# Strassen's seven products in the first feed-forward block of a block kernel on eight cores

## What was changed

For the tiles from the fifth on, the weights [gate; up] (two halves of the 1024 input features) and the normalised h (the same two halves, by the two token parts) are multiplied as 2x2 blocks by Strassen's seven products (in Winograd's form) in place of eight. Each product is 4 x 3 matmuls of 352 columns. The sums of the weights (3 instructions for each tile) are made on VectorE from the raw load, and the seven blocks are split; the seven forms of h (`form`) are made once, during the first chunk, whose four tiles stay as they were; the products are put together by seven instructions of 352 columns for each tile. Weights go in granules of 128x512, through a ring of 10; there are two staging places of 7 granules for raw loads. The chunks become 4, 4, 3, 3, 4, 4. The first two or three down tiles of a chunk do all but the chunk's last feature tile first. The first weight load comes in four pieces, ordered with x; the first tile is computed in the order of the k tiles; the sum of squares at the start goes from GpSimd to VectorE. After the first block there are 3 raw slots, then 5, 6 and 9 (`EXTRA_SLOTS`), in places of buffers that are no longer used (`late_raw`, `later_raw`, `last_raw`), before 4 throughout.

The core of the diff (the order of instructions on SyncE, TensorE, ScalarE and VectorE, in that order):

```diff
-CHUNKS = (6, 6, 5, 5)
+CHUNKS = (4, 4, 3, 3, 4, 4)
+PLAIN = CHUNKS[0]
 FIRST_TILE = tuple(sum(CHUNKS[:c]) for c in range(len(CHUNKS)))
+GRANULE = 512
+RING = 10
+STAGE = 7
...
-N_RAW = 4
-N_W = 5
+N_RAW = 3
+N_W = RING // 2
+EXTRA_FROM = ((S_V[0][3] + N_W) // 2 + N_RAW, (S_CONV + N_W) // 2 + N_RAW + 2, (S_WO + N_W) // 2 + N_RAW + 3)
+EXTRA_SLOTS = ((3, 4), (5,), (6, 7, 8))
...
+        raw = alloc("raw", [P, 2 * STAGE, GRANULE])
+        w_hi = alloc("w_hi", [P, RING, GRANULE], F32R)
+        w_lo = alloc("w_lo", [P, RING, GRANULE], F32R)
...
+            t_hi = alloc("t_hi", [P, 3, 4, PART], F32R, model)
+            t_lo = alloc("t_lo", [P, 3, 4, PART], F32R, model)
...
+            for i in range(4):
+                sp.dma_start(flat(staged(0, 3 + i, 1)), w_slabs[0][:, i * GRANULE:(i + 1) * GRANULE]).then_inc(
+                    first_landed[i] if i < 3 else load_landed[0], 16)
+                d = 2 * i + 1
                 sp.dma_start(x_t[:, d], x_in[d]).then_inc(x_loaded[d], 16)
...
+                if LOADS[d][1] == STAGE:
+                    if d == D_TILE[PLAIN]:
+                        sp.wait_ge(form_ready, FORM_T4 + 1)
+                    elif d == D_TILE[PLAIN] + 1:
+                        sp.wait_ge(form_ready, FORM_B22 + 1)
+                    sp.dma_start(flat(staged(d, 1, 1)), w_slabs[d][:, 0:GRANULE]).then_inc(load_landed[d % 2], 16)
+                    sp.dma_start(flat(staged(d, 4, 3)), w_slabs[d][:, GRANULE:4 * GRANULE]).then_inc(load_landed[d % 2], 16)
+                else:
+                    sp.dma_start(flat(staged(d, 3, 4)), w_slabs[d]).then_inc(load_landed[d % 2], 16)
...
+            for k in range(KT):
+                g = k // 2
+                pe.wait_ge(granule_split, g + 1)
+                pe.wait_ge(prep_rounded, k + 1)
+                for part, start in ((w_hi, k == 0), (w_lo, False)):
+                    for w in range(2):
+                        for h in range(2):
+                            pe.matmul(pair(B_TILE[0] + 2 * w)[:, h], part[:, g, cols(2 * w + k % 2)],
+                                      h_hi[:, k, cols(h, PART)], start=start, stop=False)
+                pe.wait_ge(prep_ready, k + 1)
+                for w, done in enumerate((gate_ready, up_ready)):
+                    for h in range(2):
+                        end = pe.matmul(pair(B_TILE[0] + 2 * w)[:, h], w_hi[:, g, cols(2 * w + k % 2)],
+                                        h_lo[:, k, cols(h, PART)], start=False, stop=k == KT - 1)
+                    if k == KT - 1:
                         end.then_inc(done, 1)
-            statistics(0, lambda h: pair(2)[:, h]).then_inc(mean_ready, 1)
-            u = 3
+            statistics(0, lambda h: pair(B_TILE[0] + 4)[:, h]).then_inc(mean_ready, 1)
...
+            def product(dst, g, n, start, stop):
+                pe.wait_ge(granule_split, g + 1)
+                pe.wait_ge(form_ready, n + 1)
+                m_hi, m_lo = form_hi(n), form_lo(n)
+                for k in range(4):
+                    hi, lo = w_hi[:, g % RING, cols(k)], w_lo[:, g % RING, cols(k)]
+                    at = pe.matmul(dst, hi, m_hi[:, k], start=start and k == 0, stop=False)
+                    if k == 0:
+                        at.then_inc(granule_used, 1)
+                    pe.matmul(dst, hi, m_lo[:, k], start=False, stop=False)
+                    end = pe.matmul(dst, lo, m_hi[:, k], start=False, stop=stop and k == 3)
+                end.then_inc(product_ready, 1)
+            def seven_products(i):
+                g, b, n = G_TILE[i], B_TILE[i], i - PLAIN
+                wait_bank(b)
+                product(part_bank(b), g, FORM_T2, True, True)
+                wait_bank(b + 1)
+                product(part_bank(b + 1), g + 1, FORM_B11, True, True)
+                wait_bank(b + 2)
+                product(part_bank(b + 2), g + 2, FORM_T3, True, True)
+                wait_bank(b + 3)
+                product(part_bank(b + 3), g + 3, FORM_T1, True, True)
+                wait_bank(b + 4)
+                product(part_bank(b + 4), g + 4, FORM_T4, True, True)
+                pe.wait_ge(p1_kept, n + 1)
+                product(part_bank(b + 1), g + 5, FORM_B21, True, True)
+                pe.wait_ge(t5_made, n + 1)
+                product(part_bank(b + 3), g + 6, FORM_B22, True, True)
+            def early(n):
+                return 3 if n == 3 else 2
...
+                for j in range(early(n)):
+                    down_part(c, j, 0, n - 1)
+                for j in range(early(n)):
+                    down_part(c, j, n - 1, n)
+                for j in range(early(n), KT):
...
+                for i in range(max(PLAIN, FIRST_TILE[c]), FIRST_TILE[c] + n):
+                    if i > FIRST_TILE[c]:
+                        second_gate(i - 1)
+                    split_to(G_TILE[i] + STAGE + 2)
...
+                    act.wait_ge(product_ready, 7 * (i - PLAIN) + 2)
+                    act.wait_ge(hid_made, i)
+                    a.activation(gbuf[:, first_part], part_bank(B_TILE[i] + 1), ACT.Copy).then_inc(p1_kept, 1)
+                    split_to(G_TILE[i] + STAGE + 6)
+                    split_to(G_TILE[i] + STAGE + 7)
+                    act.wait_ge(first_gate, i - PLAIN + 1)
+                    a.activation(gbuf[:, first_part], gbuf[:, first_part], ACT.Silu).then_inc(first_act, 1)
...
+            def normalise(dst, k0, n, part):
+                for k in range(n):
+                    v.scalar_tensor_tensor(dst[:, k], x_t[:, k0 + k, part], vec[:, V_NORM1 + k0 + k:V_NORM1 + k0 + k + 1],
+                                           rstd[:, part], ALU.mult, ALU.mult).then_inc(normed, 1)
+            def rest_of_form(n):
+                dve.wait_ge(form_rounded, n + 1)
+                v.tensor_tensor(form_lo(n), form_temp(n), form_hi(n).bitcast(F32), ALU.subtract).then_inc(form_ready, 1)
...
+            def first_sums(i):
+                d = D_TILE[i]
+                dve.wait_ge(load_landed[d % 2], LANDED[d])
+                at = STAGE * (d % 2)
+                v.tensor_tensor(staged(d, 2, 2), raw[:, at + 1:at + 5:3, :],
+                                staged(d, 6, 1).broadcast_to([P, 2, GRANULE]), ALU.add).then_inc(sums_made, 1)
+            def second_sum(i):
+                d = D_TILE[i]
+                dve.wait_ge(sums_made, 3 * (i - PLAIN) + 1)
+                v.tensor_tensor(staged(d, 0, 1), staged(d, 3, 1), staged(d, 1, 1), ALU.add).then_inc(sums_made, 1)
+            def third_sum(i):
+                d = D_TILE[i]
+                dve.wait_ge(sums_made, 3 * (i - PLAIN) + 2)
+                v.tensor_tensor(staged(d, 6, 1), staged(d, 0, 1), staged(d, 5, 1), ALU.add).then_inc(sums_made, 1)
+            def second_gate(i):
+                n, b = i - PLAIN, B_TILE[i]
+                dve.wait_ge(product_ready, 7 * n + 7)
+                dve.wait_ge(t5_made, n + 1)
+                v.tensor_tensor(gbuf[:, second_part], part_bank(b + 3), gbuf[:, second_part], ALU.add).then_inc(w_made, 1)
+            def make_hidden(i):
+                n = i - PLAIN
+                dve.wait_ge(c21_made, n + 1)
+                dve.wait_ge(first_act, n + 1)
+                dve.wait_ge(second_act, n + 1)
+                v.tensor_tensor(hid, hid, gbuf, ALU.mult).then_inc(hid_made, 1)
...
+                for i in range(max(PLAIN, FIRST_TILE[c]), FIRST_TILE[c] + n):
+                    g, b, u = G_TILE[i], B_TILE[i], i - PLAIN
+                    later = i + 2 if i + 2 < FIRST_TILE[c] + n else None
+                    if i > FIRST_TILE[c]:
+                        second_gate(i - 1)
+                    split_to(g + STAGE)
+                    if i > FIRST_TILE[c]:
+                        make_hidden(i - 1)
+                    split_to(g + STAGE + 2)
+                    dve.wait_ge(p1_kept, u + 1)
+                    v.tensor_tensor(half_sum[:, 0], part_bank(b), gbuf[:, first_part], ALU.subtract).then_inc(u2_made, 1)
+                    if i > FIRST_TILE[c]:
+                        rest_of_hidden1(i - 1, i - 1 - FIRST_TILE[c])
+                    split_to(g + STAGE + 4)
+                    dve.wait_ge(product_ready, 7 * u + 3)
+                    dve.wait_ge(u2_made, u + 1)
+                    v.tensor_tensor(half_sum[:, 1], half_sum[:, 0], part_bank(b + 2), ALU.add).then_inc(u3_made, 1)
+                    split_to(g + STAGE + 6)
+                    dve.wait_ge(product_ready, 7 * u + 4)
+                    dve.wait_ge(u3_made, u + 1)
+                    v.tensor_tensor(hid[:, second_part], half_sum[:, 1], part_bank(b + 3), ALU.subtract).then_inc(c22_made, 1)
+                    v.tensor_tensor(gbuf[:, second_part], part_bank(b + 3), half_sum[:, 0],
+                                    ALU.subtract).then_inc(t5_made, 1)
+                    if later is not None:
+                        first_sums(later)
+                    dve.wait_ge(product_ready, 7 * u + 5)
```

(134 more changed lines are left out.)

424 lines of the change are left out of this document (298 added, 126 removed).

## What the kernel has to compute

```python
for l in range(DEPTH):                       # DEPTH = 1
    x = x + 0.5 * swiglu_ffn(rmsnorm(x, ffn1_norm[l]), ffn1_w_gate[l], ffn1_w_up[l], ffn1_w_down[l])
    h = rmsnorm(x, mix_norm[l])
    proj = h @ w_in[l]
    ...                                      # causal depthwise convolution branch, dilated attention branch
    mixed = jax.nn.sigmoid(g_conv) * y_conv + jax.nn.sigmoid(g_attn) * y_attn
    x = x + mixed @ w_o[l]
    x = x + 0.5 * swiglu_ffn(rmsnorm(x, ffn2_norm[l]), ffn2_w_gate[l], ffn2_w_up[l], ffn2_w_down[l])
return rmsnorm(x, final_norm)

def swiglu_ffn(h, w_gate, w_up, w_down):
    return (jax.nn.silu(h @ w_gate) * (h @ w_up)) @ w_down
```

## Where the time went without the edit

| what | value |
|---|---|
| time, median of 3 runs | 907.33 us (906.91 to 907.45) |
| span of the profiled execution | 905.9 us |
| the eight cores | 901.6 to 905.9 us, mean granted clock 0.997 to 0.999 |
| TensorE matmul busy (PE) | 875.3 us, 97%, 5140 instructions |
| VectorE busy (DVE) | 532.6 us, 59% |
| ScalarE busy (ACT) | 345.7 us, 38% |
| GpSimd busy (POOL) | 55.3 us, 6% |
| DMA | 121.0 MB, mean 134 GB/s |
| chain that ended last | PE 79%, DMA 8%, DVE 7%, ACT 3% |

### Profiler output for the unedited kernel

One profiled execution on the slowest core, in us unless ns is written; L12 is line 12 of the kernel. 1 busy time (PEld: TensorE's weight loads), 2 busy tenths in 40 slices (PEclk: granted clock), 3 DMA queues, 4 the chain that ended last, 5 costly groups with the idle time before them and its releaser, 6 DMA issues.

```text
span 905.9 us, 12150 instructions; the slowest of 8 cores (901.6 to 905.9 us)
## 1 busy us (share of the span) xinstructions
PE 875.3 (97%) x5140; PEld 819.9 (91%) x5140; DVE 532.6 (59%) x729; ACT 345.7 (38%) x414; POOL 55.3 (6%) x43
## 2 busy tenths in 40 slices
PE   3999999999999999999999999999999999899996
PEld 2999999999999999999999989988897788887775
DVE  3853333333333333333334966977999986988786
ACT  5532211222211221112212334355224578686775
POOL 3300000000000000000000422100000003100000
PEclk9999999999999999999999999999999999999999
DMA  8630122211122202231121232448243356899993
GB/s 237 211 105 36 70 77 89 80 40 66 47 93 93 59 30 76 65 122 59 30 76 48 93 140 94 152 174 279 94 140 105 128 186 209 287 307 319 343 343 143
DMA packets 18918, 121.01 MB, mean 134 GB/s; under 512 B 2224, under 2 KB 2480, under 8 KB 6320
## 3 DMA queue, kind: packets, MB, share of 16 engines
q1 hardware_dynamic: 17856, 117.75, 38.6%
q10 hardware_dynamic: 864, 1.95, 0.7%
q0 software_dynamic: 144, 0.52, 0.2%
HBM read 119.70 MB, written 0.52 MB: 133 GB/s over the span
## 4 chain that ended last, share of the span: by engine, by line
PE 79%; DMA 8%; DVE 7%; ACT 3%; issue 2%; POOL 1%; SPq 0%; ACTq 0%; DVEq 0%
PE ps L427 18%; PE ps L429 18%; PE ps L431 18%; PE ps L397 7%; PE ps L398 7%; PE ps L399 7%; DMA raw<-w_slabs 6%; DVE w_lo L1110 5%; DMA x_t<-x_in 2%; ACT w_hi L863 1%; POOL y L377 1%; PE ps L615 1%; DVE h_lo L1124 1%; DVE denom L1248 0%; PE ps L439 0%
## 5 line engine op out<-in xcount | busy, mean ns | idle before, releaser
L1110 DVE TENSOR_TENSOR w_lo<-raw,w_hi 128x1024 fp32r<-128x1024 f32 (+2 forms) x230 | 279.5, 1233 | 60.5 <-ACT w_hi L863 58.4
L863 ACT ACTIVATE w_hi<-raw 128x1024 fp32r<-128x1024 f32 (+2 forms) x230 | 230.3, 1016 | 216.7 <-PE ps L427 104.0
L427 PE MATMUL ps<-h_hi,w_hi 128*128 128x352 f32 x704 | 228.2, 325 | 16.0 <-DVE h_lo L1124 16.0
L429 PE MATMUL ps<-h_lo,w_hi 128*128 128x352 f32 x704 | 227.5, 324 | 0.0
L431 PE MATMUL ps<-h_hi,w_lo 128*128 128x352 f32 x704 | 170.5, 324 | 0.0
L427 PEld LDWEIGHTS ps<-h_hi,w_hi 128*128 128x128 f32 x704 | 132.7, 189 | 17.9 <-issue 13.0
L429 PEld LDWEIGHTS ps<-h_lo,w_hi 128*128 128x128 f32 x704 | 133.1, 189 | 0.1
L431 PEld LDWEIGHTS ps<-h_hi,w_lo 128*128 128x128 f32 x704 | 123.3, 189 | 0.0
L429 PE MATMUL ps<-f_lo,w_hi 128*128 128x352 f32 x352 | 113.2, 322 | 0.0
L427 PE MATMUL ps<-f_hi,w_hi 128*128 128x352 f32 x352 | 113.0, 322 | 0.0
L431 PE MATMUL ps<-f_hi,w_lo 128*128 128x352 f32 x352 | 84.9, 323 | 0.0
(11 more groups left out here) (160 smaller groups left out, 1027.2 us busy)
## 6 DMA issues: line engine op xcount, KB each, us to landing
raw<-w_slabs SPq DMA_DIRECT2D x98, 1024.0 KB, 6.1
raw<-w_slabs SPq DMA_DIRECT2D x8, 768.0 KB, 4.6
raw<-w_slabs SPq DMA_DIRECT2D x8, 640.0 KB, 4.3
x_t<-x_in ACTq DMA_DIRECT2D x5, 352.0 KB, 14.3
x_t<-x_in SPq DMA_DIRECT2D x3, 352.0 KB, 14.0
raw<-w_slabs SPq DMA_DIRECT2D x2, 512.0 KB, 8.3
dist<-dists SPq DMA_DIRECT2D x1, 640.0 KB, 11.9
gain_row<-final_gain POOLq DMA_DIRECT2D x1, 512.0 KB, 4.6
```

What stands on the lines that cost most here:

```text
L427: at = pe.matmul(dst[h], hi, m_hi[:, part[h]], start=start, stop=False)
L429: pe.matmul(dst[h], hi, m_lo[:, part[h]], start=False, stop=False)
L863: a.activation(w_hi[:, s % N_W, 0:SLAB_WIDTH[s]], raw_slab(s), ACT.Copy).then_inc(slab_rounded, 1)
L1110: v.tensor_tensor(w_lo[:, s % N_W, 0:w], raw_slab(s), w_hi[:, s % N_W, 0:w].bitcast(F32), ALU.subtract).then_inc(slab_split, 1)
```

## Measured

The kernel now needs 4.9% less time.

The changed kernel takes 863.35 us (median of 4 runs, 862.54 to 864.11), the kernel before 907.12 us on the same chip; the ratio is 0.9512, 95% interval 0.9499 to 0.9526. That is 43.8 us less.

The account below looks back on a forecast made before the run. TensorE was taken as the limit in the first feed-forward block, with DMA at 0.97 of its share near the end. 907.3 - 34.5 (matmuls) - 2 (start) - 7 (end) + 5 (waits, additions) = 868.8 us, said as 869, range 857 to 882.

Parts of the forecast that it names:

- 18 tiles lose 12 matmuls each: First feed-forward block: 84 matmuls per tile in place of 96, 216 fewer in all, saving 34.5 us on the end-setting path.
- the term of plus 5 us for waits and additions in the first block: First feed-forward block: 4 us added for waits, 1 us for 16 more additions to x_t.
- 4 us for waits at chunk joints and behind late sums: First feed-forward block: TensorE was allowed 4 us of waiting at chunk joints and behind late sums.
- VectorE's work fits barely: Seven-product tiles: VectorE needs 12.5 to 13 us per tile, under TensorE's 13.4; down stages let it run ahead.
- The added 16 additions to x_t: First feed-forward block: 16 more additions to x_t were allowed 1 us.
- For the start I had put 2 us: Start of the kernel: smaller first pieces and the order by k should give 2 us.
- one of the two reasons I gave: Start of the kernel: smaller first pieces of the load, named with the order by k for a joint 2 us gain.
- For the end I had put 7 us: End of the kernel: slots filled in the calmer stretch before should give 7 us, as DMA runs at 0.97 of its share.
- the part just ahead of that block, from 750 to 800 us: From 750 to 800 us: TensorE's 4.3 us of idle time, cited in support of the 7 us gain from slots.
- The strongest way to the other side: First-block tiles: VectorE can't keep up, 16 us per tile in place of 13.4, giving 916 us; chance of slower 0.05.

## Review

### Why the prediction was right, and where it was wrong

The main cause of the outcome is that TensorE does 216 matmuls fewer in a block where it never waits. I had argued that 18 tiles lose 12 matmuls each, at 0.160 us, so 34.5 us, all of it on the path that sets the end. From the mean of squares behind the first tile to 14 us behind the end of the first feed-forward block the kernel took 506.6 us before and 472.1 after, on every core. With the seventh product simply computed twice, so that each tile has its 96 matmuls again but all the rest is as changed, that stretch was 506.6 us again and the kernel took 896.87 us in place of 863.35.

The range, 857 to 882 us, held the time, and the direction was right. The likeliest time, 869 us, was 5.5 us too high, and the step that failed is the term of plus 5 us for waits and additions in the first block ("4 us for waits at chunk joints and behind late sums, and 1 us for 16 more additions to x_t"). It measured nothing: TensorE has no wait at all from 45 us to the end of the block. The reasons behind the term were sound, but the change had met them:

- The chunk joints do cost when nothing is done about them. With the down tiles in plain order the kernel took 880.20 us, 16.8 more: six waits of 11.5 us in all, and slower matmuls around two or three of them, at a granted clock of 0.51. The two or three down tiles that do all but their last feature tile first give TensorE work for as long as the last hidden tile needs. I had read these lines in the diff and still allowed for the wait.
- That VectorE's work fits barely was right for the tiles that make sums: 11.5 us busy in 13.5, and 1.0 of the rest a fixed wait for ScalarE. I had estimated 12.5 to 13. The lengths of its instructions do add up to 12.4, but each begins a little under 0.1 us before the one ahead of it ends; and I had priced a split at a mean of 1.375 us, where it takes 1.22 us in this block before and after. With 2.4 us added to each tile's share the kernel took 872.93 us, 9.6 more. So a margin of about 1 us in each such tile was enough; that it was, because the last two tiles of a chunk make no sums (9.3 us busy) and the down stages let VectorE run ahead, is argued from the busy times.
- The added 16 additions to x_t, 0.89 us each, fell in VectorE's idle time. Work on an engine off the path has no price until that engine is late.

Two smaller terms were off in size. For the start I had put 2 us, by smaller first pieces and the order by k; it was 4.5 at the end of the first tile (34.1 us before, 29.6 after, medians of the cores). The order alone is worth 5.9 us there: about 3 us are shorter waits, and the rest most likely comes of the clock, which is full some 9 us sooner (at 15.9 us against 25.0) and which I had not thought of. The pieces cost about 1.3 us there: with the first load whole the kernel took 860.46 us, 2.9 less than the change as made. So one of the two reasons I gave had the wrong sign. Together with the pieces, what else changed at the start (the order of x's loads, the norm weights on another queue, the additions moved from GpSimd to VectorE) takes back 1.4 us: with the old order of the first tile alone put back it ended at 35.5 us, against 34.1 before. That split was not tried further, and executions with the same start differ by 0.9 us among themselves.

For the end I had put 7 us, from loads made ahead into more slots; it was 5.4. With four slots there in place of five, six and nine the kernel took 868.38 us, and from the transposes of `x_t` near the end of the first block to the end 362.4 us, against 357.3 with them and 362.7 before. The mechanism holds. What was too large is the part just ahead of that block, from 750 to 800 us: I had counted TensorE's 4.3 us of idle time there towards it, and the same 50 us after the change still have 4.4. Most of it is waits for sums and splits that pass between engines, among them 1.9 us for GpSimd's addition of the two branches. All of the gain lies in the second feed-forward block, which from the first to the last transpose of its hidden tile took 76.9 to 79.3 us by core and now takes 72.5.

The strongest way to the other side, VectorE at 16 us for each tile, did not come; with 2.4 us of work added to a tile VectorE took 14.9 us for it, and 13.4 us is TensorE's time. The price I gave it, 916 us, would have been 1% more than the time before.

### What to carry to other kernels

Where an engine never waits over a long stretch, a cut in its instruction count comes back in full, but only if the instructions which replace it fit into the idle time of the others tile by tile: add up the helper engine's busy time for the fullest tile with its fixed waits, not for the average. At each joint where a result must pass through several engines, look for work of the main engine that does not need it, and price the joint by whether that work lasts long enough. In a start that waits for inputs, order the first products so that every piece that arrives gives all the work it can, and look at how soon dense work begins: here the full clock came some 9 us sooner with the denser order. Before cutting a load into pieces, look at what else its first consumer waits for: here the first piece came early, and the norm weights beside it did not.

### What the runs showed of the hardware

- A wait of TensorE of 2.25 us cost more than itself: 1.5 us after it ended, the granted clock was 0.51 for 3.3 us, with matmuls 0.29 us apart in place of 0.16. In this kernel the clock fell at 17 of the 24 waits of 2.3 us (three on each of eight cores), sometimes just before the wait ended, and at none of the 24 of 1.4 to 1.6 us. Six waits of 11.5 us made the stretch 16.2 us longer.
- At the start the first matmuls came 0.29 us apart (in the changed kernel twelve of them, from 11.6 to 15.2 us) and then 0.16, though the granted clock's column has 1.00 for the whole start. The trace's record of the clock begins at the change, so the spacing, not the column, shows the slow stretch. With sparser work in the old order it lasted to 25.5 us.
- With four loads of 256 KB between loads of x, DMA moved 1.04 to 1.70 MB by core from 2 to 8 us (median 1.27), and with one of 1 MB 1.40 to 1.68 MB (median 1.51). The 24 KB of norm weights beside them took 7.9 to 11.2 us from issue to landing with the four, and 7.1 to 9.2 us with the one.
- VectorE's split of 1024 columns took 1.22 us, and 2.24 us on average from 500 to 540 us of the kernel before, where GpSimd was busy for 15.9 us; what slowed it was not tried.
